# Issuing the two score matmuls of a pair of key chunks as one unit

**Trace summary.** One profiled execution on the slowest core, in us unless ns is written; L12 is line 12 of the kernel. 1 busy time (PEld: TensorE's weight loads), 2 busy tenths in 40 slices (PEclk: granted clock), 3 DMA queues, 4 the chain that ended last, 5 costly groups with the idle time before them and its releaser, 6 DMA issues.

```text
span 2682.9 us, 36036 instructions; the slowest of 8 cores (2667.8 to 2682.9 us)
## 1 busy us (share of the span) xinstructions
PE 2496.4 (93%) x12244; PEld 1105.1 (41%) x12244; DVE 1728.6 (64%) x2084; ACT 1380.5 (51%) x1976; POOL 837.7 (31%) x783
## 2 busy tenths in 40 slices
PE   2999999999999999999899889998999999999997
PEld 1444444444444444444333333343444434444443
DVE  2657576773767287456878777865787547736743
ACT  3343436542454244346788668878854335424432
POOL 1000002441343144223676156730033214413420
PEclk9999999999999999999999999999999999999999
DMA  8767555447765766681010100123244764496457
GB/s 170 148 98 142 82 84 91 78 73 135 124 111 105 131 119 122 109 144 27 16 32 5 28 1 5 28 40 72 40 71 70 126 127 78 73 168 146 79 97 155
DMA packets 72164, 238.05 MB, mean 89 GB/s; under 512 B 7984, under 2 KB 9520, under 8 KB 71984
## 3 DMA queue, kind: packets, MB, share of 16 engines
q0 software_dynamic: 55280, 205.02, 45.3%
q1 hardware_dynamic: 16704, 30.72, 3.6%
HBM read 426.03 MB, written 14.68 MB: 164 GB/s over the span
## 4 chain that ended last, share of the span: by engine, by line
PE 75%; DVE 7%; ACT 6%; issue 6%; DMA 6%; SPq 0%; POOL 0%; ACTq 0%; DVEq 0%; POOLq 0%
PE ps L724 35%; PE ps L655 20%; PE ps L976 4%; ACT ev L981 4%; PE ps L986 4%; DVE ev L816 4%; PE ps L891 4%; DMA wsl<-wdn 3%; DMA h<-x_in 2%; PE ps L688 1%; PE ps L1001 1%; PE ps L911 1%; PE ps L578 1%; PE ps L1033 1%; PE ps L927 1%
## 5 line engine op out<-in xcount | busy, mean ns | idle before, releaser
L724 PE MATMUL ps<-u,wsl 128*128 128x512 bf16 x4608 | 1021.9, 380 | 22.4 <-DVE ev L816 20.7
L816 DVE SCALAR_TENSOR_TENSOR ev<-ps,par,ev 128x1023 f32<-128x1023 f32 (+1 forms) x528 | 664.9, 1278 | 210.2 <-ACT zb L810 120.4
L655 PE MATMUL ps<-ra,wsl 128*128 128x512 bf16 x2880 | 663.3, 382 | 19.8 <-DMA wsl<-wdn 15.7
L724 PEld LDWEIGHTS ps<-u,wsl 128*128 128x128 bf16 x4608 | 445.0, 98 | 568.8 <-issue 48.9
L806 ACT ACTIVATE ev<-ps,par 128x1024 f32<-128x1024 f32 x264 | 293.7, 1113 | 294.5 <-PE ps L724 290.9
L821 POOL TENSOR_TENSOR ra<-ev 128x1024 bf16<-128x1024 f32 x132 | 315.1, 2387 | 407.2 <-DVE ev L816 295.0
L655 PEld LDWEIGHTS ps<-ra,wsl 128*128 128x128 bf16 x2880 | 280.1, 98 | 363.2 <-issue 40.6
L981 ACT ACTIVATE ev<-ps 128x1024 bf16<-128x1024 f32 x336 | 333.3, 1023 | 78.1 <-PE ps L976 76.1
L976 PE MATMUL ps<-ra 128*128 128x512 bf16 x672 | 239.1, 379 | 37.9 <-ACT ev L981 37.1
L1011 POOL TENSOR_TENSOR ev<-ev 128x512 f32<-128x512 f32 x192 | 222.7, 1160 | 80.8 <-ACT ev L981 54.6
L819 ACT ACTIVATE ev<-ev 128x1024 f32<-128x1024 f32 x132 | 139.5, 1057 | 186.2 <-DVE ev L816 185.1
(11 more groups left out here) (104 smaller groups left out, 2188.8 us busy)
## 6 DMA issues: line engine op xcount, KB each, us to landing
wsl<-wup POOLq DMA_DIRECT2D x132, 512.0 KB, 5.7
wsl<-wdn POOLq DMA_DIRECT2D x96, 704.0 KB, 7.7
wsl<-win POOLq DMA_DIRECT2D x24, 768.0 KB, 8.6
wsl<-modw POOLq DMA_DIRECT2D x29, 512.0 KB, 6.6
h<-x_in SPq DMA_DIRECT2D x48, 256.0 KB, 10.2
h_out<-h SPq DMA_DIRECT2D x48, 256.0 KB, 10.5
ra<-modw POOLq DMA_DIRECT2D x19, 512.0 KB, 12.4
wsl<-wqk POOLq DMA_DIRECT2D x30, 256.0 KB, 5.6
```

Source lines behind the costliest of these rows:

```text
L655: ins = e.matmul(psv(b), w3[:, k, :], rhs_fn(k, ct), start=(k == 0), stop=(k == nk - 1))
L724: ins = e.matmul(psv(T, ct * 512, 512), w3[:, kc, lo:lo + 128], ud[:, kc, ct * 512:(ct + 1) * 512], start=(kc == 0), stop=(kc == KC - 1))
L816: return e.scalar_tensor_tensor(out=dst, in0=src, scalar=fck(j, s, c), in1=dst, op0=ALU.mult, op1=ALU.add)
```

**Timings so far.**

| | us |
|---|---|
| median of 3 runs | 2684.84 |
| lowest and highest run | 2683.01, 2790.98 |
| the profiled execution | 2684.05 |
| span of its slowest core (core 5) | 2682.9 |
| spans of all cores | 2667.8 to 2682.9 |
| TensorE matmul busy | 2496.4 (93%) |
| VectorE, ScalarE, GpSimd busy | 1728.6, 1380.5, 837.7 |
| first and last score matmul (L976) starts | 1270.1, 1901.5 |

**Reference program.**

```python
def one_block(qblk):  # (B, Qb, KV, G, Dh)
    s = jnp.einsum('bqkgd,bskd->bkgqs', qblk.astype(jnp.float32), kf) * scale
    p = jax.nn.softmax(s, axis=-1)
    return jnp.einsum('bkgqs,bskd->bqkgd', p, vf).astype(q.dtype)
...
k_all = jnp.concatenate([cache_k[:, j].astype(k_l.dtype), k_l], axis=1)
v_all = jnp.concatenate([cache_v[:, j].astype(v_l.dtype), v_l], axis=1)
y_lat = block_attention(q_l, k_all, v_all) @ attn_w_o[j]
```

**Patch.** The two score matmuls of a pair were two operations of the list, and are now one, with one place in the engine's order, one signal at its end, and a cost of two matmuls. The number of operations between a job's pairs falls by one, and the priority lead `EARLY` of 40 places is kept. The rest of the diff adds switches (`START2`, `ROPE`, `STAT`, `STATN`, `SPLIT`, `SPLIT2`) whose values keep the former code, and is cut here.

```diff
                     sb_ = Tile(PA, 2)
                     pt = Tile(EV, 1)
-                    for x, (k0, vch) in enumerate(two):
-                        o = P.op("pe", lambda e, sb_=sb_, k0=k0, v3=v3, j=j, q_ap=q_ap, x=x: e.matmul(
-                            v3(psv(sb_, x * 512)), kt[:, j, k0:k0 + 128], q_ap, start=True, stop=True),
-                            reads=KK(j, k0, 128) + qk, writes=[sb_], cost=c_mm(1, 512))
-                        o.prio -= EARLY
+                    def sc(e, sb_=sb_, two=two, v3=v3, j=j, q_ap=q_ap):
+                        for x, (k0, vch) in enumerate(two):
+                            ins = e.matmul(v3(psv(sb_, x * 512)), kt[:, j, k0:k0 + 128], q_ap, start=True, stop=True)
+                        return ins
+                    o = P.op("pe", sc, reads=[k for k0, _ in two for k in KK(j, k0, 128)] + qk, writes=[sb_], cost=c_mm(2, 512))
+                    o.prio -= EARLY
```

More of the change, by code:

```diff
@@ L38 @@
 COS = "pool"
+START2 = False
+ROPE = "pe"
+STAT = "pe"
+STATN = "pe"
+SPLIT = False
+SPLIT2 = False
 LATE = 60
@@ L381, in build_program @@
     rope = din("rope", [2, 128, TS])
-    rrot = din("rrot", [128, 128])
+    rrot = din("rrot", [128, 128]) if ROPE != "dma" else None
     h_out = dout("h_out", [128, KC, TT])
@@ L403, in build_program @@
         ones32_t = sb("ones32", 128, F32)
-        rrot_t = sb("rrotsb", 128, F32)
+        rrot_t = sb("rrotsb", 128, F32) if ROPE != "dma" else None
         silu_t = sb("silu", 16, BF16)
@@ L463, in build_program, with load_x @@
         P.dma("sp", par, params, P_N * 512, writes=["par"])
-        def load_x(ui, after=(), cts=(0, 1)):
+        def load_x(ui, after=(), cts=(0, 1), q="sp"):
             for ct in cts:
@@ L468, in load_x @@
                     c0 = ui * 1024 + ct * 512
-                    P.dma("sp", h[:, kc, c0:c0 + 512], x_in[:, kc, c0:c0 + 512], 262144,
+                    P.dma(q, h[:, kc, c0:c0 + 512], x_in[:, kc, c0:c0 + 512], 262144,
                           reads=list(after), writes=[("h", kc, 2 * ui + ct)])
-        load_x(0)
+        load_x(0, cts=(0,) if START2 else (0, 1))
         P.op("dve", lambda e: e.memset(ones, 1.0), writes=["ones"])
@@ L564, in UK, with ones_sum, norm_gen @@
             return [("u", kc, ct) for kc in range(KC)]
-        def norm_gen(U, l, ai, bpart, alt=False, first=False, split=False):
+        def ones_sum(s, k, ss, rs, by):
+            if by == "pe":
+                P.op("pe", lambda e: e.matmul(psv(ss), ones, sqv(s), start=(k == 0), stop=(k == KC - 1)),
+                     reads=[s, "ones"], writes=[ss], cost=c_mm(1, 512))
+                return
+            cost = c_pool(512) if by == "pool" else c_dve(512)
+            if k == 0:
+                P.op(by, lambda e: e.tensor_copy(out=psv(ss), in_=sqv(s)), reads=[s], writes=[ss], cost=cost)
+            elif k < KC - 1:
+                P.op(by, lambda e: e.tensor_tensor(out=psv(ss), in0=psv(ss), in1=sqv(s), op=ALU.add), reads=[s, ss], writes=[ss], cost=cost)
+            else:
+                P.op(by, lambda e: e.tensor_tensor(out=fbv(rs), in0=psv(ss), in1=sqv(s), op=ALU.add), reads=[s, ss], writes=[rs], cost=cost)
+                P.op("pe", lambda e: e.matmul(psv(ss), ones32_t[:], fbv(rs), start=True, stop=True), reads=[rs, "ones32"], writes=[ss], cost=c_mm(1, 512, 4))
+        def norm_gen(U, l, ai, bpart, alt=False, first=False, split=False, by="pe"):
             mv, cf = mvs[l], cfs[l]
@@ L577, in norm_gen @@
                          reads=[("h", kc, ht)], writes=[s], cost=c_act(512))
-                    P.op("pe", lambda e, s=s, kc=kc, ss=ss: e.matmul(psv(ss), ones, sqv(s), start=(kc == 0), stop=(kc == KC - 1)),
-                         reads=[s, "ones"], writes=[ss], cost=c_mm(1, 512))
+                    if kc == KC - 1:
+                        rs = Tile(FB, 1)
+                    ones_sum(s, kc, ss, rs if kc == KC - 1 else None, by)
                     if kc % 2:
                         yield
-                rs = Tile(FB, 1)
                 rstd(ss, rs, fbv, 512, D)
@@ L607, in proj_post_gen, with rstd_and_add @@
             kept = {}
-            def rstd_and_add(ct, ss, ys):
+            def rstd_and_add(ct, ss, ys, rs):
                 hc0 = U.h0 + ct * 512
                 n = 511 if (U is S0 and fix is None and ct == 1) else 512
-                rs = Tile(FB, 1)
                 rstd(ss, rs, fbv, 512, D)
@@ L687, in proj_post_gen @@
                          reads=[b], writes=[s], cost=c_act(512))
-                    P.op("pe", lambda e, s=s, m=m, ss=ss: e.matmul(psv(ss), ones, sqv(s), start=(m == 0), stop=(m == KC - 1)),
-                         reads=[s, "ones"], writes=[ss], cost=c_mm(1, 512))
+                    if m == KC - 1:
+                        rs = Tile(FB, 1)
+                    ones_sum(s, m, ss, rs if m == KC - 1 else None, STAT if nk > KC and not (last and U is PU) else "pe")
                     yield
-                rstd_and_add(ct, ss, ys)
+                rstd_and_add(ct, ss, ys, rs)
                 if fix and ct == 0:
@@ L742, in boundary, with conv_in_gen @@
             return t, r, rk
-        def conv_in_gen(U, alt):
+        def conv_in_gen(U, alt, pre={}):
             ck = lambda j, i: par[:, P_CK + j * 8 + i:P_CK + j * 8 + i + 1]
             for i in range(8):
-                wt = load_w(win[i], KC * 384)
+                wt = pre[i] if i in pre else load_w(win[i], KC * 384)
                 csb = Tile(EV, 2)
@@ L910, in qk_gen @@
                 return
-            P.op("pe", lambda e: e.matmul(psv(b), rrot_t[:], evv(Y), start=True, stop=True), reads=[Y, "rrot"], writes=[b], cost=c_mm(1, 512, 4))
+            if ROPE == "dma":
+                Z = Tile((FB, TM)[ct], 1)
+                zv = lambda: fbv(Z)
+                zk = [("z", id(Z), i) for i in range(4)]
+                for i in range(4):
+                    d0 = 32 * (i ^ 1)
+                    P.dma("sp", lambda d0=d0: zv()[d0:d0 + 32, :], lambda i=i: evv(Y)[32 * i:32 * i + 32, :], 65536, reads=[Y, Z], writes=[zk[i]])
+            else:
+                zv = lambda: psv(b)
+                zk = []
+                P.op("pe", lambda e: e.matmul(psv(b), rrot_t[:], evv(Y), start=True, stop=True), reads=[Y, "rrot"], writes=[b], cost=c_mm(1, 512, 4))
             P.op(COS, lambda e: e.tensor_tensor(out=evv(X), in0=evv(Y), in1=tab[:, 0, ct * 512:(ct + 1) * 512], op=ALU.mult),
                  reads=[Y] + TK, writes=[X], cost=c_dve(512) if COS == "dve" else c_pool(512))
-            P.op("dve", lambda e: e.tensor_tensor(out=evv(Y), in0=psv(b), in1=tab[:, 1, ct * 512:(ct + 1) * 512], op=ALU.mult),
-                 reads=[b] + TK, writes=[Y], cost=c_dve(512))
+            P.op("dve", lambda e: e.tensor_tensor(out=evv(Y), in0=zv(), in1=tab[:, 1, ct * 512:(ct + 1) * 512], op=ALU.mult),
+                 reads=[Z] + zk + TK if zk else [b] + TK, writes=[Y], cost=c_dve(512))
             P.op("dve", lambda e: e.tensor_tensor(out=dst, in0=evv(Y), in1=evv(X), op=ALU.add), reads=[Y, X], writes=dk, cost=c_dve(512))
@@ L1048, in build_program @@
         run(mod_gen(0, [1, 0], homes=[0, 2, 4, 6, 16, 18, 20]))
+        pre = {}
+        if START2:
+            pre[0] = load_w(win[0], KC * 384)
+            load_x(0, cts=(1,), q="pool")
         run(norm_gen(S0, 0, 0, 0, alt=True, first=True))
@@ L1059, in loading @@
                 yield
-            if ui == 1:
+            if ui == 1 and ROPE != "dma":
                 P.dma("sp", rrot_t[:], rrot, 65536, writes=["rrot"])
-        run(weave(loading(conv_in_gen(S0, True), 1), chain(norm_gen(S1, 0, 0, 0), mod_gen(0, [2], HM)), 3.3))
+        run(weave(loading(conv_in_gen(S0, True, pre), 1), chain(norm_gen(S1, 0, 0, 0), mod_gen(0, [2], HM)), 3.3))
         run(conv_out_gen(S0))
@@ L1068, in build_program @@
         run(conv_out_gen(PU))
-        for U, nxt, side in ((S0, lambda: norm_gen(S1, 0, 2, 3), [5]), (S1, lambda: norm_gen(PU, 0, 2, 3), [0, 1, 2]),
-                             (PU, lambda: norm_gen(S0, 1, 0, 0), [3, 4, 5])):
+        for U, nxt, side in ((S0, lambda: norm_gen(S1, 0, 2, 3, by=STATN), [5]), (S1, lambda: norm_gen(PU, 0, 2, 3, by=STATN), [0, 1, 2]),
+                             (PU, lambda: norm_gen(S0, 1, 0, 0, by=STATN, split=SPLIT2), [3, 4, 5])):
             run(weave(ffn_in_gen(U, 0), mod_gen(0 if U is S0 else 1, side), 0.75))
@@ L1077, in build_program @@
         run(attend_gen(S1))
-        run(weave(wo_gen(S1), norm_gen(S0, 1, 0, 0), 1.3))
+        run(weave(wo_gen(S1), norm_gen(S0, 1, 0, 0, split=SPLIT), 1.3))
         run(attn_in_gen(S0, False, True))
@@ L1084, in build_program @@
         run(weave(wo_gen(PU), norm_gen(S0, 1, 2, 3), 1.3))
-        for U, nxt in ((S0, lambda: norm_gen(S1, 1, 2, 3)), (S1, lambda: norm_gen(PU, 1, 2, 3)), (PU, None)):
+        for U, nxt in ((S0, lambda: norm_gen(S1, 1, 2, 3, by=STATN)), (S1, lambda: norm_gen(PU, 1, 2, 3, by=STATN)), (PU, None)):
             run(ffn_in_gen(U, 1))
@@ L1130, in _host_layout @@
```

(7 more changed lines are left out.)

**Effect.** Change in run time: -1.5%.

The changed kernel takes 2647.48 us against 2685.13 us, a ratio of 0.985 with a 95% interval of 0.9836 to 0.9864: 37.65 us less. These medians are of six runs each, of which two after and one before were slow (2790.98 us and more); the ratio is of the others, whose medians are 2644.8 and 2684.8 us. The profiled execution took 2642.8 us, its slowest core spans 2641.7 us.

A forecast was written before the change was run, and what follows sets the result against it. It took a TensorE-ScalarE loop to bound the middle of sample attention jobs; 0.34 x 2.5 x 32, about 27 us saved, about half of a possible 54, gave 2658 us, range 2634 to 2688.

The forecast's parts named there:

- The bound: Middle of a sample attention job: exponential, gap, score, 0.43 us of value matmuls, score; one turn takes 2.28 us for two exponentials.
- The size: Sample attention: 0.34 us per two pairs, five couples in each of 32 jobs, 54 us; about half counted, 27 us.
- The half: Sample attention jobs: only about half of the possible 54 us counted, 0.34 x 2.5 x 32, about 27 us.
- The first reason: End of a sample job: sums of ones keep TensorE full, so order changes nothing there; no separate size given.
- The second reason: Sample jobs: VectorE at 9.92 us and GpSimd's long additions hold buffers when the pace rises; no separate size given.
- ScalarE then sets the pace: Sample jobs after the change: loop about 1.85 us, below two exponentials' 1.94, so 0.34 us per two pairs is available.
- The way to the other side: Sample pairs: fused pair waits at queue head, 0.35 us gap every pair, 56 us more, 2741 us; slower by over 2%: 0.03.
- The saved signals are small: Sample pairs: the one semaphore signal saved by the change is small; no size in us given.
- the stages outside attention keep their order but for the edges: Stages outside attention: their order stays the same except at the edges; no size given.

**Why the prediction was right, and which term was too small.**

The main cause of the gain: the second score matmul of a pair no longer stands behind other work in TensorE's in-order queue. Before, it did in 314 of the 320 sample pairs, in 280 of them behind two value matmuls and in 28 behind the fp32 sum at the end of a job. The scheduler's simulation let a dependent TensorE operation start only 0.1 us after the one before it, and the other work slipped in. The exponential needs both scores, so 0.43 us of value matmuls, or 0.86 us of the sum, lay in the loop of exponential, freed buffer and scores. With the pairs put side by side in the old kernel by that one term of the scheduler, still two operations and two signals, the two stretches of sample jobs took 328.6 us in place of 371.4; the changed kernel's take 332.1. With the second score put back behind two value matmuls in 253 pairs of the changed kernel's order, they took 358.2 and the kernel 2677.6 us, against 2687.2 of the kernel before in the same set of runs.

- *The bound: a loop between TensorE and ScalarE, 2.28 us for two exponentials.* Right. After the change two exponentials come in 2.10 us, and the wait of TensorE for ScalarE before scores fell from 37.1 to 5.2 us in the whole kernel.
- *The size, 0.34 us for each couple of pairs, five in a job, 54 us in all, of which half was counted: 27 us.* This term was too small: the two stretches of jobs gave 39.3 us, the whole kernel 37.7, some 70% of the 54. The half was a guess with two reasons, not a sum, and the range was wide enough to hold its error. The first reason was that the end of a job, full of sums on TensorE, gains nothing from an order. It fell: before, ScalarE stood idle there too, 0.40 and 0.64 us, while TensorE was full and the parted scores waited among its work. ScalarE and then TensorE at the end of a job, kernel before, core 5:

```profile
1405.78 1.02 ACT L981 ACTIVATE ev<-ps 128x1024 bf16<-128x1024 f32 x1 [0.40 <-PE ps L976]
1407.45 1.02 ACT L981 ACTIVATE ev<-ps 128x1024 bf16<-128x1024 f32 x1 [0.64 <-PE ps L976]
```

```profile
1405.90 0.38 PE L976 MATMUL ps<-ra 128*128 128x512 bf16 x1
1406.11 1.02 PE L1033 MATMUL ps<-ev,ones 128*128 128x512 f32 x2
1406.97 0.59 PE L976 MATMUL ps<-ra 128*128 128x512 bf16 x2
```

  The exponential at 1407.45 needed the score of 1406.97, and the sum stood before it. A busy TensorE was not one that worked on what the next wait needed. The second reason was that VectorE and GpSimd would hold the buffers. Directly they did so little, as the exponentials' group in the changed kernel shows, core 4, over 15 jobs of 165.9 us together:

```profile
L1012 ACT ACTIVATE ev<-ps 128x1024 bf16<-128x1024 f32 x147 | 142.3, 1022 | 16.1 <-PE ps L1007 13.2 <-POOL ev L1042 1.3 <-DVE ps L1054 0.8
```

  But VectorE, with the waits between its own instructions, was taken for 161.2 of these 165.9 us, so it may still be what holds the pace from there on.
- *ScalarE then sets the pace, at 1.94 us for two exponentials.* It did not: the pace became 2.10 us, and ScalarE worked 144.8 of the 165.9 us. That is why not all 54 us came. TensorE itself needs 158 of these 165.9 us and VectorE 161.2; which of the two is the floor was not separated. That there is a floor is shown by a run of the changed kernel with one value matmul put between the scores: 0.22 us in the loop cost the sample jobs 7.9 us in all, and with two the next 0.22 us cost another 18.2.
- *The way to the other side: the fused pair waits alone at the head of the queue, a gap at every pair, 56 us more.* It did not come; TensorE stood idle before scores for 7.3 us in the whole kernel, where it had been 37.9. Older value matmuls are still there to run while a buffer is awaited, now ahead of the pair and not inside it.
- *The saved signals are small, and the stages outside attention keep their order but for the edges.* The first held: the old kernel with both signals kept and the pairs side by side was no slower in the jobs (328.6 us against 332.1). The second held for the change: outside the jobs it cost 1.7 us on core 4. But edges can cost more: the old kernel with its pairs side by side took 9.9 us more than the changed one behind its last sample job on that core, and why was not tried.

A longer priority lead, which the change brings along since a pair is one list entry less, gave nothing by itself: 40 places raised to 48 in the old kernel made 2689.2 us against 2687.2, within the interval.

**What to carry to other kernels.**

Where an engine's in-order queue feeds a consumer that needs several results at once, issue them next to each other, and look for foreign work between them even where the engine looks full. Work out the loop through the buffer, and compare it with the need of the busiest engine, waits between its own instructions included: here only the excess cost much. If a list scheduler makes the order, look at its small terms: a modelled 0.1 us that the engine never waits for parted nearly every pair.

**What the runs showed of the hardware.**

The cores begin the attention at two different times, whatever the kernel. VectorE's first reciprocal, at the end of the first sample job, came at 1288.7 us on core 4 and 1297.3 on core 5 before, and at 1296.6 and 1287.6 after, with TensorE's order the same up to the attention. In each of the six traces of this study one core of each neighbouring pair (0 and 1, 2 and 3, and so on) was 7 to 14 us behind the other there. From there on the jobs take the same time on both within 0.1 us. So the slowest core carries some 9 us that belong to neither kernel, and a gain is better read from a stretch on one core than from two spans. What makes the difference was not tried.
